# Expert products of a mixture-of-experts trunk in plain fp32 on four 32-column tiles, with a ring of fourteen raw panels

## The chip, the cores and the metric

The kernel runs on one core of a Trainium2 chip. The metric is the device time of one execution in microseconds (us). Three executions of the kernel before were timed; their median is what the forecast is compared with.

## The reference

The program is a trunk of two layers over 256 tokens of width 1024, all in fp32. Each layer is a token mixer (four parallel branches, then two projections) and a channel mixer, each with a residual addition. The channel mixer is a dense SwiGLU in layer 0 and a choice of 2 of 8 experts in layer 1; a final RMSNorm follows. The part that the change touches is the expert layer:

```python
def swiglu(h, wg, wu, wd):
    return (jax.nn.silu(h @ wg) * (h @ wu)) @ wd
def moe_swiglu(h, router, wg, wu, wd):
    logits = (h @ router).astype(jnp.float32)
    top_val, top_idx = lax.top_k(logits, TOP_K)
    probs = jax.nn.softmax(top_val, axis=-1)
    ...
    for e in range(N_EXPERTS):
        out = out + combine[..., e:e + 1] * swiglu(h, wg[e], wu[e], wd[e]).astype(jnp.float32)
```

Each expert has two 1024 x 3584 matrices and one 3584 x 1024 matrix, 44.04 MB together; eight experts are 352.3 MB. On the inputs of this case the reference's router gives the experts 56, 56, 62, 66, 69, 57, 71 and 75 tokens.

## The kernel before, in words

**Panels.** Every weight comes through a ring as a panel of 128 partitions x 2048 fp32 (1.05 MB), brought by two 512 KB DMAs on SyncE's (SP's) queue; `raw_in[slot]` counts them in. The ring has six places: three in `raw_ring`, three in `arena` (`raw`, L174 to L177). TensorE (PE) does not read the raw panel. ScalarE (ACT) copies it, rounded to fp32r, into `hi_ring` (`to_hi`, L558 to L562); VectorE (DVE) writes the rest, raw minus hi, into `lo_ring` (`to_lo`, L1581 to L1584); both rings have three places. A product is then three fp32r products, hi by lo, lo by hi and hi by hi, added up in PSUM (`split_mm`, L1002 to L1006).

**An expert.** Each of the eight experts takes its tokens in a slot of up to 128 tokens; an expert with more would get further slots, each a whole pass over that expert's weights. The first expert's tokens are gathered by products with a matrix of picks (`gather_first`). Those of later experts are fetched by the GpSimd engine (POOL) with an indirect DMA of 128 rows of 4 KB (`fetch`, L507 to L513) and turned by eight transposes on PE (`turn_rows`, L1472). A pass has seven steps of 512 hidden columns. A step takes four panels of the gate and up matrices (`exp_up`, L1483 to L1493: 16 split products of 128x512) and two panels of the down matrix for the hidden columns of the step before (`exp_down`, L1501 to L1514: 8 split products of 128x512): 72 fp32r products of 512 columns. Between them ACT applies silu (`exp_silu`, L924 to L927), DVE multiplies, PE turns the hidden block by four transposes (`exp_turn`, L1495 to L1499), and ACT and DVE split it into hi and lo (`exp_hid_hi`, L929; `exp_hid_lo`, L2190 to L2193). So there are 42 panels an expert and 336 in all. When an expert is through, DVE scales its output by the routing weights and POOL adds the rows into `sums` in DRAM by an indirect DMA (`put`, L515 to L522). The last expert's output is instead split and scattered by products on PE (`scatter`, L1540), added to x, which POOL has loaded from `sums` (L545), and normed and stored.

**What sets the order.** Every engine runs a list written out by hand; loops run over experts 1 to 7. SP issues panels in the order of their use, and before panel p it waits until DVE has split panel p - 5 (L409):

```python
sp.wait_ge(lo_ready, p - (FRING - 1))
sp.dma_start(v[:, 0:h, :], src[:, 0:h, :]).then_inc(raw_in[slot], 16)
sp.dma_start(v[:, h:2 * h, :], src[:, h:2 * h, :]).then_inc(raw_in[slot], 16)
```

ACT waits for the panel and for the place in `hi_ring` that PE must have left (`panel_used`, L561), DVE waits for ACT, PE waits for DVE (`exp_weights`, L1480). POOL's list is: keep the rows of the normed x and of x in DRAM (L502 to L505, `rows_kept`), then for each expert fetch the next rows and put the rows of the one before. Elsewhere in the program two product forms are used that bear on the change: plain fp32 products that read unsplit operands at L1311, and products with a narrow output, two 64-column tiles at L1296 and L1297 and four 32-row tiles at L1179.

Of the kernel before, what the change touches and what calls it, by code (L numbers as in the profile page):

```python
# [54 lines left out]
EXTRA = 3  # L55
SLOTS = NE + EXTRA + 1

# [32 lines left out]
for _n, _w in (("ident", 128), ("tri", 128), ("ones", 128), ("strict", 128),  # L90
               ("swap", 128), ("cosq", 256), ("sinq", 256), ("cosi", 256), ("sini", 256), ("iota", 128),
               ("invcnt", 64), ("far", 256), ("causal", 128), ("rev8", 8), ("iota8", 8), ("rep4", 128), ("place", 4)):
# [16 lines left out]
A_END = A_CUM + 256  # L109
# [3 lines left out]
A_ROWS, A_OUT = 7680, 8704  # L113
A_PICKS = A_OUT
# [3 lines left out]
def build(nc, x_d, gains_d, gcols_d, consts_d, params_d, w_in, w_br, w_out, fg, fu, fd, mg, mu, md, out_d, rows_d, sum_d, cums_d):  # L118
# [3 lines left out]
    with ctx:  # L122
# [7 lines left out]
        hi_ring = sb("hi_ring", [128, HRING, PANEL], f32r)  # L130
        lo_ring = sb("lo_ring", [128, HRING, PANEL], f32r)
# [5 lines left out]
        hid_hi = sb("hid_hi", [128, EXP_F], f32r)  # L137
        hid_lo = sb("hid_lo", [128, EXP_F], f32r)
        pick = sb("pick", [128, NB, 128], f32r)
# [13 lines left out]
        place_out = sb("place_out", [128, 1], mybir.dt.uint32)  # L153
        pairs = [ctx.enter_context(nc.psum_tensor(f"pair{i}", [128, 1024], f32)) for i in range(2)]
# [18 lines left out]

        def raw(slot):  # L174
            if slot < MRING:
                return raw_ring[:, slot * PANEL:(slot + 1) * PANEL]
            return arena[:, A_RAW + (slot - MRING) * PANEL:A_RAW + (slot - MRING + 1) * PANEL]  # L177
# [7 lines left out]
        raw_in = [sem(f"raw_in{i}") for i in range(FRING)]  # L185
# [5 lines left out]
        names = ["squared", "meaned", "rooted", "normed", "x_summed", "out_block", "gathered_half", "hx_hi_half", "hx_lo_half", "dense_part", "x_in1", "first_gain", "zeros_set", "first_hi", "first_lo", "turned", "hT_hi_done", "hT_lo_done",  # L191
                 "ki_turned", "ki_copied", "roped", "k_swapped", "k_copied", "indexed", "relued", "scored",
                 "masked", "glued", "conved", "ln_summed", "centred", "ln_squared", "ln_varied", "ln_rooted",
                 "ln_scaled", "pooled", "pool_mixed", "branch_f", "branch_hi", "branch_lo", "merged_done",
# [3 lines left out]
                 "acol_read", "cum_done", "cum_copied", "arow_read", "decay_exp", "mixm_done", "y_done", "y_read",  # L198
                 "gated", "rms_squared", "rms_summed", "rms_rooted", "merge_read", "out_read",
                 "gu_silu", "hid_done", "hid_hi_done", "hid_lo_done", "hid_turned", "down_done", "down_read",  # L200
# [57 lines left out]
        def exp_at(n, k):  # L258

            return k if isinstance(n, int) and n == 0 else 6 * n - 2 + k  # L260
# [2118 lines left out]
```

## Time and profile before

| what | value |
|---|---|
| time, median of 3 runs | 1787.58 us (1786.74 to 1787.98) |
| profiled execution, span | 1784.6 us |
| PE, PE weight loads, DVE, ACT, POOL busy | 98%, 83%, 83%, 64%, 5% |
| DMA over the span | 499.96 MB, mean 280 GB/s |
| of these, SP's queue q1 | 479.66 MB |
| expert panels within them | 336 of 1.05 MB, 352.3 MB |

The profiled execution has no time of its own beside its span; the median lies 3.0 us above that span. Busy shares are of the span. PE busy is modelled from pipelined products: products that overlap each count with their whole length, so a PE that is busy all the time need not be at its peak. The DMA share is the packet time of the core's 16 DMA engines, and overlapping packets can carry it somewhat over 1.

### The profile page before, as it was taken

To read this page: it belongs to the slowest core of one execution; us is meant where nothing else is said; L and a number is where in the kernel's file an instruction comes from. 1 tells how busy PE (TensorE), PEld (TensorE's weight loads), DVE (VectorE), ACT (ScalarE), POOL (GpSimd) and SP (SyncE) were. 2 spreads that over 40 slices of the span, in tenths; PEclk is the share of its full clock that TensorE was granted. 3 is DMA by queue.
4 is the path that set the end of the run, shared out by engine and by line. 5 is a ranking of instruction groups with operands and counts; after the bars stand their busy time and mean duration, and the time that the engine had idled before them with its cause. 6 is when DMAs were issued, how large, how long until landed. Compare 5 with 4: busy or idle time off the path is not lost.

```text
span 1784.6 us, 25322 instructions
## 1 busy us (share of the span) xinstructions
PE 1740.4 (98%) x9235; PEld 1472.8 (83%) x9235; DVE 1485.7 (83%) x1503; ACT 1148.2 (64%) x997; POOL 83.4 (5%) x99
## 2 busy tenths in 40 slices
PE   8999999999999989999999999999999999999997
PEld 8987777999999867777888888888888888888886
DVE  7998886544479988868879889898898898988987
ACT  5466664434354667646767777777777777777775
POOL 0200000000002000000010000000000000000000
PEclk9999999999999999999999999999999999999999
DMA  7644546655256445468989999999999999999994
GB/s 258 209 163 143 167 142 218 209 189 186 82 172 197 166 142 166 142 237 311 369 311 367 394 375 381 394 361 390 383 370 395 375 376 395 358 395 379 372 395 173
DMA packets 243720, 499.96 MB, mean 280 GB/s; under 512 B 20608, under 2 KB 53392, under 8 KB 243520
## 3 DMA queue, kind: packets, MB, share of 16 engines
q1 hardware_dynamic: 237648, 479.66, 74.7%
q0 software_dynamic: 6000, 19.34, 3.7%
q8 instruction: 45, 0.74, 0.2%
q14 instruction: 27, 0.22, 0.0%
HBM read 488.96 MB, written 7.88 MB: 278 GB/s over the span
## 4 chain that ended last, share of the span: by engine, by line
PE 78%; DVE 15%; ACT 4%; issue 2%; DMA 0%; SPq 0%; DVEq 0%; ACTq 0%
PE pair L1005 55%; PE aux L1005 20%; DVE lo_ring L1583 5%; PE pair L1498 1%; ACT hi_ring L562 1%; DVE arena L1701 1%; DVE arena L1827 1%; DVE arena L1841 1%; DVE small L1840 0%; DVE arena L1871 0%; PE aux L1475 0%; DVE mrg L1806 0%; DVE arena L1772 0%; DMA raw_ring<-in_w_in 0%; PE aux L1468 0%
## 5 line engine op out<-in xcount | busy, mean ns | idle before, releaser
L1583 DVE TENSOR_TENSOR lo_ring<-raw_ring,hi_ring 128x2048 fp32r<-128x2048 f32 (+1 forms) x275 | 621.3, 2262 | 114.9 <-ACT hi_ring L562 113.4
L562 ACT ACTIVATE hi_ring<-raw_ring 128x2048 fp32r<-128x2048 f32 (+1 forms) x275 | 520.7, 1895 | 239.2 <-PE pair L1005 164.6
L1583 DVE TENSOR_TENSOR lo_ring<-arena,hi_ring 128x2048 fp32r<-128x2048 f32 x183 | 418.3, 2289 | 76.1 <-ACT hi_ring L562 75.5
L1005 PE MATMUL pair<-lo_ring,hT_hi 128*128 128x512 f32 x1152 | 457.5, 397 | 6.1 <-DVE lo_ring L1583 4.4
L1005 PE MATMUL pair<-hi_ring,hT_hi 128*128 128x512 f32 x1152 | 449.1, 390 | 0.0
L1005 PE MATMUL pair<-hi_ring,hT_lo 128*128 128x512 f32 x1152 | 448.8, 390 | 0.0
L562 ACT ACTIVATE hi_ring<-arena 128x2048 fp32r<-128x2048 f32 x183 | 351.1, 1923 | 138.0 <-PE pair L1005 72.8
L1005 PEld LDWEIGHTS pair<-lo_ring,hT_hi 128*128 128x128 f32 x1152 | 216.3, 188 | 56.4 <-DVE lo_ring L1583 6.4
L1005 PEld LDWEIGHTS pair<-hi_ring,hT_hi 128*128 128x128 f32 x1152 | 216.2, 188 | 46.2
L1005 PEld LDWEIGHTS pair<-hi_ring,hT_lo 128*128 128x128 f32 x1152 | 216.5, 188 | 42.2
L1005 PE MATMUL pair<-hT_lo,hi_ring 128*128 128x256 f32 (+1 forms) x848 | 240.3, 283 | 3.5 <-DVE hT_lo L1624 3.5
L1005 PE MATMUL pair<-hT_hi,lo_ring 128*128 128x256 f32 (+1 forms) x848 | 239.8, 283 | 0.0
L1005 PE MATMUL pair<-hT_hi,hi_ring 128*128 128x256 f32 (+1 forms) x848 | 239.8, 283 | 0.0
L1005 PE MATMUL aux<-lo_ring,hid_hi 128*128 128x512 f32 x448 | 176.5, 394 | 1.0 <-DVE lo_ring L1583 0.7
L1005 PE MATMUL aux<-hi_ring,hid_hi 128*128 128x512 f32 x448 | 175.3, 391 | 0.0
L1005 PE MATMUL aux<-hi_ring,hid_lo 128*128 128x512 f32 x448 | 175.1, 391 | 0.0
L1005 PEld LDWEIGHTS pair<-hT_lo,hi_ring 128*128 128x128 f32 (+1 forms) x848 | 161.6, 191 | 5.0 <-DVE lo_ring L1672 3.0
L1005 PEld LDWEIGHTS pair<-hT_hi,lo_ring 128*128 128x128 f32 (+1 forms) x848 | 161.6, 191 | 0.4
L1005 PEld LDWEIGHTS pair<-hT_hi,hi_ring 128*128 128x128 f32 (+1 forms) x848 | 161.6, 191 | 0.0
L1005 PEld LDWEIGHTS aux<-lo_ring,hid_hi 128*128 128x128 f32 x448 | 84.6, 189 | 19.9 <-issue 2.0
L1005 PEld LDWEIGHTS aux<-hi_ring,hid_hi 128*128 128x128 f32 x448 | 84.5, 189 | 17.8
L1005 PEld LDWEIGHTS aux<-hi_ring,hid_lo 128*128 128x128 f32 x448 | 84.7, 189 | 17.3
(323 smaller groups left out, 1663.2 us busy)
## 6 DMA issues: line engine op xcount, KB each, us to landing
raw_ring<-in_mu SPq DMA_DIRECT2D x222, 512.0 KB, 5.9
arena<-in_mg SPq DMA_DIRECT2D x220, 512.0 KB, 6.1
raw_ring<-in_w_in SPq DMA_DIRECT2D x120, 512.0 KB, 4.4
arena<-in_md SPq DMA_DIRECT2D x114, 512.0 KB, 6.0
raw_ring<-in_md SPq DMA_DIRECT2D x110, 512.0 KB
raw_ring<-in_w_br SPq DMA_DIRECT2D x32, 512.0 KB, 4.4
raw_ring<-in_w_out SPq DMA_DIRECT2D x16, 512.0 KB, 4.7
raw_ring<-in_fg SPq DMA_DIRECT2D x12, 512.0 KB, 6.5
```

Of the source, the lines that this page charges most:

```text
L562: nc.scalar.activation(hi_ring[:, h, 0:cols], raw(slot)[:, 0:cols], ACT.Copy).then_inc(hi_ready, 1)
L1005: ins = pe.matmul(out, l, r, start=first and n == 0, stop=last and n == 2, skip_group_check=True)
L1498: ins = pe.transpose(pairs[1][:, k * 128:(k + 1) * 128], ar(A_HID + k * 128, 128), C("ident"))
L1583: nc.vector.tensor_tensor(lo_ring[:, h, 0:cols], raw(slot)[:, 0:cols], hi_ring[:, h, 0:cols].bitcast(f32), ALU.subtract).then_inc(lo_ready, 1)
L1701: ins = nc.vector.scalar_tensor_tensor(dst, src, W("conv_dw", g * CONV_W + t), dst, ALU.mult, ALU.add)
L1827: ins = nc.vector.scalar_tensor_tensor(sc, ar(A_P + h * w, w), ar(A_MISC + 8 * b + h, 1), consts[:, far - w:far] if h == 0 else sc, ALU.mu ...
L1841: link(nc.vector.match_replace(sc, best, sc, TAKEN))
```

## The change

In the expert layer alone, the split into hi and lo is removed, and PE reads the raw panels in plain fp32. A slot holds up to 96 tokens where it held 128 (an expert can now have up to two extra slots, and the tables of the routing grow for that). For each 128-deep slice of a panel, PE issues three rounds of four products. The four products of a round lie in four 32-column tiles of the array, each with a stationary block of 128 x 32 tokens and 256 moving columns. Tiles 0 to 2 hold the three token blocks of 32 and take chunk r of the weight columns in round r; tile 3 takes token block r with the fourth chunk. So a step is 12 slices of 12 products: 144 products in 36 rounds. The accumulators are 768 columns of `pairs[0]` (gate and up) and of `aux` (down); in partitions 96 to 127 lies the fourth chunk.

The ring has fourteen panels: three in `raw_ring`, four in `arena`, one in the memory of x (slot 8, after `rows_kept`), and six in what were the hi and lo rings. SP waits before panel p for PE's use of panel p - 13; a gate and up panel now holds 256 rows of both matrices. PE waits for `raw_in` itself. The hidden block and the gathered rows are turned by DVE in 32x32 blocks: 16 instructions a step in place of PE's four transposes, and 12 an expert in place of PE's eight; a copy on ACT (`hx_copy`) follows the latter. ACT's silu and DVE's product cover 384 columns where they covered 512. An expert's output is copied by ACT from PSUM (`out_copy`), three DMAs of 32 rows x 1 KB on POOL's queue (`relay`) move the fourth chunk to its rows, and ACT scales it (`out_scale`), where DVE did one scaling. `fetch` and `put` move 96 rows. POOL's load of x at the end waits until PE has used slot 8 for the last time, panel 330 of 336. After the last expert the output is split in two parts (512 and 256 columns), SP relays its fourth chunk by six small DMAs, and the scatter runs in four parts, of which the last waits for them. On ACT and DVE the two early splits of the first two expert panels go too.

The diff, cut to its core:

```diff
@@ sizes
-EXTRA = 3
+XRING = 14
+X_SLOT = 8
+TILE = 32
+TILES = 4
+CAP = 96
+EXTRA = 5
@@ SP
+            def exp_free(j, s, k):
+                p = exp_at(j, s, k)
+                if isinstance(p, int) and p == MRING + 4:
+                    sp.wait_ge(panel_used, EXP_BASE)
+                if isinstance(p, int) and p == X_SLOT:
+                    sp.wait_ge(rows_kept, 64)
+                if not (isinstance(p, int) and p < XRING):
+                    sp.wait_ge(panel_used, p + (EXP_BASE - (XRING - 1)))
+                return raw(exp_slot(j, s, k)), raw_in[exp_slot(j, s, k)]
-            def exp_up(n, e, s):
-                for w, k0 in ((mg, 0), (mu, 2)):
-                    for kh in range(2):
-                        exp_panel(n, k0 + kh, w[bass.ds(e, 1), kh * 512:(kh + 1) * 512, s * EXP_F:(s + 1) * EXP_F]
-                                  .rearrange("a (k p) n -> p (a k) n", p=128), EXP_F)
+            def exp_up(j, e, s):
+                for k in range(4):
+                    panel, landed = exp_free(j, s, k)
+                    v = panel.rearrange("p (k g n) -> p k g n", k=2, g=2)
+                    for g, w in enumerate((mg, mu)):
+                        sp.dma_start(v[:, :, g, :], w[bass.ds(e, 1), k * 256:(k + 1) * 256, s * EXP_F:(s + 1) * EXP_F]
+                                     .rearrange("a (k p) n -> p (a k) n", p=128)).then_inc(landed, 16)
...
+            for t in range(TILES - 1):
+                sp.wait_ge(S["oe_lo_done"], t // 2 + 1)
+                for part in (oe_hi, oe_lo):
+                    v = part.bitcast(f32)
+                    sp.dma_start(v[t * TILE:(t + 1) * TILE, 768:1024], v[CAP:128, t * 256:(t + 1) * 256]).then_inc(last_relaid, 16)
@@ POOL
+            def relay(j):
+                pool.wait_ge(S["out_copied"], j + 1)
+                pool.sem_inc(pool_ready, 1)
+                for t in range(TILES - 1):
+                    pool.dma_start(arena[t * TILE:(t + 1) * TILE, X_OUT + 768:X_OUT + 1024],
+                                   arena[CAP:128, X_OUT + t * 256:X_OUT + (t + 1) * 256]).then_inc(relaid, 16)
...
+                relay(j - 1)
...
+            pool.wait_ge(panel_used, EXP_PANELS * m + (EXP_BASE + EXP_PANELS * NE - XRING + X_SLOT + 1))
             pool.sem_inc(pool_ready, 1)
             pool.dma_start(x[:, :, :], sum_d[0:T, :].rearrange("(b p) d -> p b d", p=128)).then_inc(sums_in, 16)
@@ ACT
             def expert(j, first=False):
                 for s in range(EXP_STEPS):
-                    n = j * EXP_STEPS + s
-                    if not (first and s == 0):
-                        exp_hi(n, 0)
-                        exp_hi(n, 1)
-                    exp_hi(n, 2)
...
+                    if s == 1 and not first:
+                        out_copy(j - 1)
+                    exp_silu(j, s)
+                    if s == 3 and not first:
+                        out_scale(j - 1)
+                hx_copy(j + 1)
@@ PE
+            def exp_up(j, s):
...
+                pe.wait_ge(S["hid_done"], j * EXP_STEPS + (DENSE_STEPS + s))
                 for k in range(KT):
...
+                    if k % 2 == 0:
+                        pe.wait_ge(*exp_in(j, s, k // 2))
+                    v = raw(exp_slot(j, s, k // 2)).rearrange("p (k g c n) -> p k g c n", k=2, g=2, n=128)[:, k % 2, :, :, :]
+                    for r in range(TILES - 1):
+                        for c in range(TILES):
+                            t, chunk = (c, r) if c < TILES - 1 else (r, TILES - 1)
+                            ins = pe.matmul(pairs[0][c * TILE:(c + 1) * TILE, r * 256:(r + 1) * 256],
+                                            hx[:, k, t * TILE:(t + 1) * TILE], v[:, :, chunk, :],
+                                            start=(k == 0 and r != 1), stop=(k == KT - 1), skip_group_check=True)
+                    if k % 2:
                         ins.then_inc(panel_used, 1)
...
             def expert(j, first=False):
...
                 for s in range(EXP_STEPS):
...
-                    n = j * EXP_STEPS + s
-                    exp_up(n, first and s == 0)
+                    exp_up(j, s)
...
-                    if s == 5:
-                        turn_rows(j + 1)
                     if s == 1 and not first:
-                        pe.wait_ge(S["out_scaled"], j)
+                        pe.wait_ge(S["out_copied"], j)
                     if s:
-                        exp_down(n, 4, s - 1)
+                        exp_down(j, s, 4, s - 1)
                     elif not first:
-                        exp_down(n, 4, EXP_STEPS - 1)
-                    exp_turn(n)
+                        exp_down(j, 0, 4, EXP_STEPS - 1)
@@ DVE
+            def exp_turn(j, s):
+                dve.wait_ge(S["hid_done"], j * EXP_STEPS + (DENSE_STEPS + s + 1))
+                if not opening(j, s):
+                    dve.wait_ge(panel_used, exp_at(j, s, 5) + (EXP_BASE + 1))
+                for c in range(TILES):
+                    for f in range(TILES):
...
+                        ins = nc.vector.transpose(out, src[:, :, f * TILE:(f + 1) * TILE])
+                ins.then_inc(S["hid_turned"], 1)
...
             def expert(j, first=False):
                 for s in range(EXP_STEPS):
...
+                    if s == EXP_STEPS - 1:
+                        turn_rows(j + 1)
+                    exp_hid(j, s)
+                    exp_turn(j, s)
```

## Rows read from the trace of the kernel before

**Rows 1.** The page's first part and the 40 slices of the span, DMA rate.

```profile
span 1784.6 us, 25322 instructions
...
PE 1740.4 (98%) x9235; PEld 1472.8 (83%) x9235; DVE 1485.7 (83%) x1503; ACT 1148.2 (64%) x997; POOL 83.4 (5%) x99
...
GB/s 258 209 163 143 167 142 218 209 189 186 82 172 197 166 142 166 142 237 311 369 311 367 394 375 381 394 361 390 383 370 395 375 376 395 358 395 379 372 395 173
```

**Rows 2.** The page's chain of work that ended last, by engine.

```profile
PE 78%; DVE 15%; ACT 4%; issue 2%; DMA 0%; SPq 0%; DVEq 0%; ACTq 0%
```

**Rows 3.** Silu of the expert steps, all 56 instructions (L927).

```profile
L927 ACT ACTIVATE arena<-pair x56: 569/575/598, 818.2 to 1756.5; 128x512 f32<-128x512 f32 x56
```

**Rows 4.** Windows: stretch, busy by engine, PE clock, DMA share, GB/s.

```profile
1180.00:1300.00 120.00, 120.00 (x549) 99.40 (x548) 107.15 (x60) 89.84 (x59) 6.49 (x4) 1.00 1.03 381
```

**Rows 5.** Timeline of PE: split products of an expert step (start, us).

```profile
1177.66 0.39 PE L1005 MATMUL pair<-lo_ring,hT_hi 128*128 128x512 f32 x1
...
1180.16 0.39 PE L1005 MATMUL pair<-hi_ring,hT_hi 128*128 128x512 f32 x1
```

**Rows 6.** Groups of instructions in 830 to 1757 us: one half of the lo splits.

```profile
L1583 DVE TENSOR_TENSOR lo_ring<-raw_ring,hi_ring 128x2048 fp32r<-128x2048 f32 x164 | 375.2, 2292 | 52.1 <-ACT hi_ring L562 51.4
```

**Rows 7.** Waits of SP's queue: us in total, times, longest.

```profile
SPq L410 <- DVE lo_ring L1583: 601.5, 328, 17.1
```

**Rows 8.** Timeline of PE: four plain fp32 products of 256 columns, and the next.

```profile
747.42 1.89 PE L1311 MATMUL pair<-arena,consts 128*128 128x256 f32 x8
748.96 0.58 PE L1005 MATMUL pair<-lo_ring,hT_hi 128*128 128x512 f32 x1
```

**Rows 9.** Timeline of PE: pairs of 64-column tiles, fp32, and the next product.

```profile
741.00 0.66 PE L1296 MATMUL aux<-arena 128*64 128x256 f32 x4
741.48 0.40 PE L1297 MATMUL aux<-arena 128*64 128x128 f32 x4
741.80 0.50 PE L1005 MATMUL pair<-lo_ring,hT_hi 128*128 128x512 f32 x1
```

**Rows 10.** Timeline of PE: eight fp32 products in four 32-row tiles.

```profile
635.01 1.15 PE L1179 MATMUL aux<-arena 32*128 32x256 f32 x16
```

**Rows 11.** Windows, columns as in rows 4: transfers with and without indirect ones, and the end.

```profile
1080.00:1092.00 12.00, 12.00 (x56) 9.95 (x56) 11.05 (x6) 8.54 (x6) 1.32 (x1) 1.00 1.04 351
...
1120.00:1140.00 20.00, 20.00 (x94) 16.56 (x93) 17.72 (x10) 14.91 (x10) 0.00 (x0) 1.00 1.04 397
...
1580.00:1600.00 20.00, 20.00 (x92) 16.53 (x91) 17.65 (x10) 14.93 (x11) 0.00 (x0) 1.00 1.04 394
...
1758.00:1774.00 16.00, 14.50 (x65) 11.12 (x63) 11.30 (x10) 9.18 (x10) 0.00 (x0) 1.00 0.08 30
```

**Rows 12.** Timeline of SP's queue: the fourteenth expert DMA issue and the next.

```profile
791.25 1.23 SPq L411 DMA_DIRECT2D raw_ring<-in_mu  x1
809.61 0.37 SPq L410 DMA_DIRECT2D raw_ring<-in_mu  x1
```

**Rows 13.** Timeline of POOL: the last of the four DMAs that keep rows.

```profile
798.58 0.55 POOL L505 DMA_DIRECT2D sums<-x  x1
```

**Rows 14.** DMA issues: times, KB each, median us from issue to landing; code queue.

```profile
q8 instruction: 45, 0.74, 0.2%
...
x<-sums POOLq DMA_DIRECT2D x1, 1024.0 KB, 8.9
...
sums<-x POOLq DMA_DIRECT2D x1, 512.0 KB, 13.2
...
arena<-arena POOLq DMA_DIRECT2D x16, 12.0 KB, 3.9
arena<-rows,place_in POOLq DMA_INDIRECT x8, 7.7
sums<-arena,place_out POOLq DMA_INDIRECT x7, 10.6
```

**Rows 15.** Chain that ended last, 1760 to 1785 us: PE's last expert products.

```profile
1770.81 3.05 PE aux L1005 x12
```

More of the change, by code:

```diff
@@ L229, in build @@
             else:
-                EXP_USE0 = list(uses)
+                EXP_USE0 = list(uses) + [0] * (XRING - FRING)
         MREADY = [{}, {}]
@@ L919, in exp_hi @@
-            def exp_hi(n, k):
-                slot = exp_slot(n, k)
-                to_hi(EXP_BASE + exp_at(n, k), slot, EXP_USE0[slot] + exp_use(n, k), PANEL, (EXP_BASE + exp_at(1, k) if not
-                      (isinstance(n, int) and n == 0) else EXP_BASE + k) % HRING)
-            def exp_silu(n):
-                act.wait_ge(panel_used, EXP_BASE + exp_at(n, 1) + 1)
-                act.wait_ge(S["hid_done"], DENSE_STEPS + n)
-                nc.scalar.activation(ar(A_SG, EXP_F), pairs[0][:, 0:EXP_F], ACT.Silu).then_inc(S["gu_silu"], 1)
@@ new lines, in exp_down @@
+            def exp_down(j, s0, k0, s, parts=False):
+                pe.wait_ge(S["hid_turned"], j * EXP_STEPS + s0)
+                for f in range(EXP_F // 128):
+                    if f % 2 == 0:
+                        pe.wait_ge(*exp_in(j, s0, k0 + f // 2))
+                    v = raw(exp_slot(j, s0, k0 + f // 2)).rearrange("p (k n) -> p k n", n=D)[:, f % 2, :]
+                    for r in range(TILES - 1):
+                        for c in range(TILES):
+                            t, chunk = (c, r) if c < TILES - 1 else (r, TILES - 1)
+                            o = X_HIDT + f * CAP + t * TILE
+                            ins = pe.matmul(aux[c * TILE:(c + 1) * TILE, r * 256:(r + 1) * 256], ar(o, TILE),
+                                            v[:, chunk * 256:(chunk + 1) * 256], start=(s == 0 and f == 0 and r != 1),
+                                            stop=(s == EXP_STEPS - 1 and f == 3), skip_group_check=True)
+                        if parts and f == 3 and r:
+                            ins.then_inc(S["part_down"], 1)
+                    if f % 2 and not (parts and f == 3):
+                        ins.then_inc(panel_used, 1)
@@ L1551, in _ @@
-            hxh = hT_hi[:, 0:4, :].rearrange("p k t -> p (k t)")
-            hxl = hT_lo[:, 0:4, :].rearrange("p k t -> p (k t)")
-            oeh = hT_hi[:, 4:8, :].rearrange("p k t -> p (k t)")
-            oel = hT_lo[:, 4:8, :].rearrange("p k t -> p (k t)")
+                for part in range(4):
+                    if part < 3:
+                        pe.wait_ge(S["oe_lo_done"], part // 2 + 1)
+                    else:
+                        pe.wait_ge(last_relaid, 96)
+                    o = part * 256
+                    for b in range(NB):
+                        out = aux[:, 1024 + o:1280 + o] if b == 0 else pairs[0][:, o:o + 256]
+                        for n, src in enumerate((oe_lo, oe_hi)):
+                            ins = pe.matmul(out, pickT[0:CAP, b, :], src[0:CAP, o:o + 256], start=(n == 0 and part % 2 == 0),
+                                            stop=(n == 1), skip_group_check=True)
+                        if part % 2:
+                            ins.then_inc(S["scattered"], 1)
```

408 lines of the change are left out of this document (176 added, 232 removed).

## The prediction

> **What bounds the kernel now.** I read the page's first part and slices, then the chain of waits, then windows, then the timeline of the expert stage. The page shows a PE busy 98% of 1784.6 us, with transfers at 311 to 395 GB/s in the second half [rows 1]. The chain is PE for 78% and DVE for 15% [rows 2]. The expert stage runs from the first expert product at about 812 to the last at 1773.9 [rows 15]: more than half of the time. Its 56 silus, 8 experts of 7 steps, stand from 818.2 to 1756.5 [rows 3], so a step takes 938.3/55 = 17.06 us. In it PE is busy 120.00 us of 120.00 [rows 4]; the reader must not take that for a peak, but the pace agrees: between the starts of 12 split products lie 2.50 us, 0.227 each [rows 5], so a step's 72 take 16.34, and the four transposes and the joints make up the rest. DVE has 2.29 us for each lo split [rows 6], six a step, 13.8 of 17.06: close behind, not the bound. SP waits 601.5 us for lo splits, 328 times, once for each panel after the eighth [rows 7]. So PE holds back the splits and these hold back the transfers.
>
> The second thing to see is how little room the transfers have. Their share is 1.03 already and they move 381 GB/s [rows 4]; where no indirect transfer lies among them 394 to 397 [rows 11]. Six panels a step are 6.29 MB; at 396 GB/s that is 15.9 us. So freeing PE can bring a step from 17.06 to about 16, not further.
>
> **PE after.** A step is 36 rounds. A plain fp32 product of 256 columns is recorded as two halves. Eight halves end 1.89 us after the first start; with the last as long as the 0.39 of a split product [rows 5], seven spacings make 1.50, 0.214 each, so 0.43 a product. The next product starts 1.54 us after the first, 0.385 each [rows 8]: the lower reading. Whether products in column tiles run at the same time is shown for two tiles of 64 columns: two products of 256 columns take 0.48 us from the first start to the next pair's, one alone 0.43, and two pairs of 256 and 128 columns take 0.80 in all, where in a row they would take 3 x 0.43 = 1.29 [rows 9]. Four row tiles bring eight products in 1.15 us where 3.4 would be needed one by one [rows 10]. Four column tiles with four different moving operands are not shown. Bounds for a round: 0.385, or 0.533 if each round paid its fill as these two pairs did (0.80/1.5). I take 0.43, since a round follows 35 others and the 0.48 holds a fresh start: 36 x 0.43 = 15.5 us a step, 108.4 an expert, and nothing else is left on PE: the turns go to DVE. Silu, product and turn lie beside PE's next products: PE has the down half of the step before (12 rounds, 5.2 us) between the end of up and the next up, and ACT's silu took 0.57 us for 512 columns [rows 3], now 384. If that cover went, each step would pay silu and product, about 1 us. DVE's 16 turns have the next up half, 10.3 us, and its 2.29 us splits are gone.
>
> **The transfers after.** Today 7 panels are issued before the stage (the fourteenth DMA at 791.25), and the next waits until 809.61 [rows 12]. After, panel 7 follows at once and panel 8 waits for `rows_kept`: the last of POOL's four DMAs is issued at 798.58 and lands 13.2 us later [rows 13, 14], at 811.8. I let the stream run from 814 with 328 panels left, 343.9 MB. At 396 GB/s [rows 11]: 868.5 us. Beside them lie the indirect transfers. Around a put the rate is 351 instead of 397 over 12 us [rows 11], 1.4 us lost, and its own 0.52 MB take 1.3; a fetch has its 1.3: 4.0 an expert, with 96 rows of 128 it is 3.0, seven times 21. Relays: 0.1 MB an expert, 2 us in all. Code: PE's expert body grows from 7 x 160 to 7 x 144 x 4 recorded instructions, 3.6 times, and the code queue moved 0.74 MB today [rows 14]; an estimate of three times that again, 2 MB, is 5 us. The stream ends at 814 + 868.5 + 21 + 2 + 5 = 1710.5. PE at 108.4 an expert keeps up with transfers at about 114, so only the last panel lies behind it: landing 2, then half a panel's wait and products, 2.6: 1715.1. SP's wait for p - 13 has only later panels behind it, in order of use; with fourteen places it ends long before the transfer's turn. In the hidden case, PE late, it is what holds the queue.
>
> **POOL, ACT, the tail.** POOL's relay stands ahead of put; fetch stands ahead of both, so the next rows come first. ACT's `out_scale` in step 3 waits for the relay, and behind it stands the silu of step 4; the relay starts in step 1, so it has two steps, 31 us, for an issue and 3.9 of landing [rows 14]. The indirect put takes 10.6 to land and a fetch 7.7 [rows 14], with most of an expert's time for either. POOL's load of x waits for panel 330; nothing stands behind it on POOL. Six panels are some 15 us of PE, the load takes 8.9 [rows 14], so it is in before the first addition; its 1 MB falls after most panels have landed. If it were late, its cost would be bounded by those 8.9 us. The first expert's tables have 16 links where there were 8, beside its first up products; I cost them at nothing, and at 2 us if they delay the first hidden block. The tail took 10.7 us from PE's last product (1770.81 + 3.05) to 1784.6 [rows 1, 15]. The output's fourth chunk now goes through six DMAs first: 0 if the other three parts of the scatter cover them, at most the 3.9 of the nearest row [rows 14]; I take 4 whole, as the covering products are short. Tail 14.7.
>
> **The sum.** 1715.1 + 14.7 = 1729.8 as a span. The median lies 3.0 above the profiled span, so 1732.8: a gain of 55 us or 3%. Token counts of 56 to 75 stay under 96, so there is no ninth pass.
>
> **A rule that speaks against it.** The rows show 44.04 MB an expert moved in 119.4 us and stretches at 397 GB/s [rows 3, 11]. The Trainium skill, "TensorE: Matmul & The Clock Gate", Part 3, gives three column tiles of 32 a measured speedup of 2.38, not three. By that, four tiles would give 3.17, a step 144 x 0.43/3.17 = 19.5 us and a total near 1920 (an estimate from that page), which is rival A below; the page's model puts this loss in the fill and start of a single pack, which the pairs of rows 9 also show and a running row of rounds need not repeat.
>
> **Rivals.**
>
> *A: the tiles do not run freely beside each other* (slower). Place: PE, each round. It decides at 17.06/36 = 0.474 us a round, which the pairs' 0.48 [rows 9] just passes. At 0.48 the stage takes 56 x 17.3 = 968: 812 + 968 + 14.7 + 3 = 1797. At 0.533: 36 x 0.533 = 19.2 a step, 1075, so 1905. It can also come from issue: a round has 16 recorded instructions (4 tiles, two halves, each a load and a product), 27 ns each at 0.43; the nearest row has 32 in 1.15 us, 36 ns [rows 10], which would be 0.575 a round and 1989. For it: no row has four column tiles, or recorded instructions that dense over a longer time. Against: in rows 9 and 10 the time is that of the columns and one fill; nothing there waits for issue. 0.14.
>
> *B: the transfers go no faster than in a long window of today*, 381 over all bytes [rows 4]. 343.9 + 7 x 0.8 MB at 381 are 917, relays and code 7, landing and last products 4.6: 814 + 917 + 7 + 4.6 + 14.7 + 3 = 1760. For it: the share is above 1 with today's short ring already. Against: today's mean is held down by SP's waits. 0.16.
>
> *C: the transfers are the bound already* and PE only looks busy: then an expert stays at 119.4 less the 1 us of fewer rows, 7 us less in all, and the tail takes 4 back: 1785. For it: share 1.03 in every window. Against: SP's 601.5 us on DVE [rows 7] and the rates of rows 11; PE runs through without a pause at 0.227 a product, which no late transfer would allow. 0.05.
>
> *D: the change doesn't do what it says*, further slots because of the cap of 96: each is 42 panels, 111 us. Excluded by the counts of tokens. 0.01.
>
> *E: PE alone sets the end*: 812 + 868 + 14.7 + 3 = 1698. The panels would have to come in 868 less the 28 of fetches, puts, relays and code, at 409 GB/s, 3% over the best of rows 11. It is the low end of the main case.
>
> **Numbers.** Main case (with E) 0.64 from 1698 to 1750, likeliest 1733. B 0.16, C 0.05, A and D 0.15. The range that leaves out no more than 2 in 10 runs from 1700 to 1788: main case, B and most of C. A measurement can tell about 0.2%, 3.6 us, from no change. Faster by more than that: main, B and a part of C, 0.82; the same: C and the edge of A, 0.04; slower: 0.14.
>
> **What would show it.** In the profile after: rounds whose starts lie 0.43 us apart and the four products of one within some tens of ns; PE waiting for `raw_in` rather than for DVE, idle some 5% of the stage; SP seldom waiting on `panel_used` except in bursts; DMA near 396 GB/s from 814 to 1710; step about 16 us; DVE and ACT mostly idle in the stage. It is wrong if SP waits most of the stage on `panel_used` while PE is never without a panel (A), or if DMA's share stays over 1 with less than 385 GB/s (B), or if the tail from the last product exceeds 15 us.

## The result and the profile after

The changed kernel takes 1775.24 us (median of 4 runs, 1774.80 to 1776.26) where the kernel before takes 1787.51: a ratio of 0.9932, 95% interval 0.9920 to 0.9944, 0.7% faster. The forecast was 1733 us, so the sign was right and the size was not: 12 us came of 55.

The page after, its first part, the rate of the transfers in 40 slices, the code queue and the chain:

```profile
span 1773.5 us, 48458 instructions
...
PE 1689.9 (95%) x21059; PEld 1196.5 (67%) x21059; DVE 955.3 (54%) x2102; ACT 488.2 (28%) x619; POOL 66.8 (4%) x120
...
GB/s 255 202 155 142 173 161 179 228 180 181 119 136 195 163 156 165 153 162 369 392 387 384 386 384 387 382 378 380 381 385 381 380 385 382 378 379 378 385 383 168
...
q8 instruction: 177, 2.90, 0.7%
...
PE 80%; DVE 13%; issue 3%; ACT 2%; DMA 1%; SPq 0%; DVEq 0%; ACTq 0%
```

Beside [rows 1, 2]: DVE and ACT are relieved as the diff says, and the transfers gain little (once they run steadily, 378 to 392 GB/s in the slices where 358 to 395 stood). "issue" in the chain has grown from 2% to 3%, and the code queue from 45 packets to 177 [rows 14]. PE's timeline and its waits say what that is.

Timeline of PE after, first inside a step, then at the end of expert 1; below it ACT's silu (L965) ahead of that place and the two behind it:

```profile
1199.80 4.50 PE L1524 MATMUL pair<-late_ring,hx 128*32 128x256 f32 x80
...
1039.76 0.82 PE L1541 MATMUL aux<-late_ring,arena 128*32 128x256 f32 x12
1046.34 7.77 PE L1524 MATMUL pair<-late_ring,hx 128*32 128x256 f32 x96 [5.76 <-issue]
```

```profile
1035.55 0.49 ACT L965 ACTIVATE arena<-pair 128x384 f32<-128x384 f32 x1 [15.05 <-PE pair L1524]
...
1059.44 0.49 ACT L965 ACTIVATE arena<-pair 128x384 f32<-128x384 f32 x1 [22.67 <-PE pair L1524]
...
1074.98 0.49 ACT L965 ACTIVATE arena<-pair 128x384 f32<-128x384 f32 x1 [9.54 <-PE pair L1524]
```

Eighty recorded halves are twenty sets of four tiles. Less the length of the last (0.39) they start 4.11/19 = 0.216 us apart: the pace of one full-array product's halves [rows 8]. So four column tiles really run beside each other, 0.43 us a round. But ahead of 1046.34, behind the last down product of expert 1, PE stands still for 5.76 us and no engine releases it.

All waits of PE from 818 to 1745 us after (us in total, times, longest), and windows around one such pause (1274.7 to 1281.2) and behind it (columns as in rows 4):

```profile
PE pair L1524 <- issue: 36.9, 7, 6.5
PE pair L1524 <- DVE arena L2218: 1.2, 1, 1.2
```

```profile
1268.00:1272.00 4.00, 4.00 (x80) 2.39 (x76) 2.01 (x5) 1.22 (x2) 1.15 (x2) 1.00 1.04 390
...
1274.70:1281.20 6.50, 0.37 (x5) 0.00 (x0) 4.31 (x16) 0.00 (x0) 0.00 (x0) 0.90 1.04 332
1281.20:1283.00 1.80, 1.79 (x20) 0.89 (x24) 0.00 (x0) 0.00 (x0) 0.00 (x0) 0.50 1.02 385
1283.00:1285.00 2.00, 2.00 (x24) 0.91 (x20) 0.00 (x0) 0.00 (x0) 0.00 (x0) 0.50 1.02 378
...
1287.00:1289.00 2.00, 2.00 (x44) 1.16 (x40) 0.00 (x0) 0.00 (x0) 0.00 (x0) 1.00 1.04 383
```

The granted clock is 1.00 (2.4 GHz) before the pause, 0.50 (1.2 GHz) behind it and 1.00 again by 1287. So one pause costs more than its 6.1 us: a step with it takes some 24.3 us from silu to silu (23.9 to 24.9), the others 15.54, but for two in the first expert. There are six such steps, one at each jump back of PE's loop; together they cost about 6 x 8.8 = 53 us. For a panel PE does not wait once.

Waits of SP's queue after, beside [rows 7], and a long window:

```profile
SPq L458 <- DMA sums<-x: 19.8, 1, 19.8
SPq L448 <- PE pair L1524: 11.3, 7, 3.7
```

```profile
1000.00:1600.00 600.00, 569.57 (x10316) 323.24 (x10312) 199.91 (x667) 30.54 (x51) 22.13 (x35) 0.97 1.04 382
```

SP hardly waits for free places: its rows for PE in the expert stage, four at L448 and L458, sum to 23 us, where 601.5 us of waits for lo splits stood. The queue is seldom short of places and still moves no more than 382 GB/s, at a share of 1.04. So two limits lie close together: PE with its pauses, which sets the time here, and the transfers.

### The profile page after: what moved, and what is told of

It reads as the page before. It is cut to its first block, busy times and chain, and to the rows that moved or that the text cites. A ratio compares the mean times of both kernels' runs of the same rounds, so it can differ in the third digit from the quotient of the medians.

```text
span 1773.5 us, 48458 instructions
## 1 busy us (share of the span) xinstructions
PE 1689.9 (95%) x21059; PEld 1196.5 (67%) x21059; DVE 955.3 (54%) x2102; ACT 488.2 (28%) x619; POOL 66.8 (4%) x120
## 4 chain that ended last, share of the span: by engine, by line
PE 80%; DVE 13%; issue 3%; ACT 2%; DMA 1%; SPq 0%; DVEq 0%; ACTq 0%
PE pair L1524 34%; PE pair L1041 24%; PE aux L1541 17%; DVE lo_ring L1612 4%; PE aux L1041 3%; DVE arena L1730 1%; ACT hi_ring L612 1%; DVE arena L1870 1%; DVE arena L1856 1%; DVE small L1869 1%; DMA raw_ring<-in_w_in 0%; DVE arena L1801 0%; PE aux L1504 0%; PE aux L1285 0%; DVE arena L1749 0%
## 5 line engine op out<-in xcount | busy, mean ns | idle before, releaser
L2234 DVE STREAM_TRANSPOSE arena<-arena 32x96 f32<-32x96 f32 x896 | 241.7, 270 | 241.1 <-PE aux L1541 229.9
L1524 PE MATMUL pair<-late_ring,hx 128*32 128x256 f32 x4512 | 269.3, 393 | 37.0 <-issue 36.9
L1612 DVE TENSOR_TENSOR lo_ring<-raw_ring,hi_ring 128x2048 fp32r<-128x2048 f32 (+2 forms) x107 | 237.0, 2215 | 59.2 <-ACT hi_ring L612 58.4
L965 ACT ACTIVATE arena<-pair 128x384 f32<-128x384 f32 x56 | 27.5, 490 | 843.3 <-PE pair L1524 843.3
L1524 PEld LDWEIGHTS pair<-late_ring,hx 128*32 128x32 f32 x4512 | 146.2, 114 | 151.5 <-issue 55.3
L612 ACT ACTIVATE hi_ring<-raw_ring 128x2048 fp32r<-128x2048 f32 (+2 forms) x107 | 198.1, 1855 | 107.2 <-PE pair L1041 77.5
L1524 PE MATMUL pair<-arena,hx 128*32 128x256 f32 x3120 | 176.6, 379 | 1.2 <-DVE arena L2218 1.2
L1541 PE MATMUL aux<-late_ring,arena 128*32 128x256 f32 x2400 | 141.2, 386 | 0.0
L1041 PE MATMUL pair<-lo_ring,hT_hi 128*128 128x512 f32 x256 | 104.8, 409 | 3.9 <-DVE lo_ring L1612 2.8
L1041 PE MATMUL pair<-hi_ring,hT_lo 128*128 128x512 f32 x256 | 101.4, 396 | 0.0
L1041 PE MATMUL pair<-hi_ring,hT_hi 128*128 128x512 f32 x256 | 101.4, 396 | 0.0
```

The costliest lines, as they stand in the source:

```text
L612: nc.scalar.activation(hi_ring[:, h, 0:cols], raw(slot)[:, 0:cols], ACT.Copy).then_inc(hi_ready, 1)
L965: nc.scalar.activation(ar3(X_SG, 3, 128), gate_up[:, :, 0, :], ACT.Silu).then_inc(S["gu_silu"], 1)
L1041: ins = pe.matmul(out, l, r, start=first and n == 0, stop=last and n == 2, skip_group_check=True)
L1524: ins = pe.matmul(pairs[0][c * TILE:(c + 1) * TILE, r * 256:(r + 1) * 256], hx[:, k, t * TILE:(t + 1) * TILE], v[:, :, chunk, :], start=(k ...
L1541: ins = pe.matmul(aux[c * TILE:(c + 1) * TILE, r * 256:(r + 1) * 256], ar(o, TILE), v[:, chunk * 256:(chunk + 1) * 256], start=(s == 0 and ...
L1612: nc.vector.tensor_tensor(lo_ring[:, h, 0:cols], raw(slot)[:, 0:cols], hi_ring[:, h, 0:cols].bitcast(f32), ALU.subtract).then_inc(lo_ready, 1)
```

## The experiments

**Is it the jump? e1_unrolled, e3_half_bytes, e14_thin_loop, e4_before_thrice.**

```diff
 # e1_unrolled, on PE alone
-            with pe.Fori(1, NE) as j:
-                expert(j)
+            for j in range(1, NE):
+                expert(j)
```

> The changed kernel with PE's loop over experts 1 to 7 written out. Theory J (each jump back in PE's loop of 4032 recorded instructions waits about 6.3 us for code that is not at hand, and half the clock for some 5 us behind it; 6 jumps of 8.6 us): the six pauses vanish, all steps at 15.54 us. If the transfers can then give 396 GB/s: 1775 - 52 = 1723. Theory J with transfers as the next bound (theory T: they cannot pass some 382 to 386 GB/s of all bytes): 1741 to 1752, and PE waits for raw panels late in the stage. Rival W (the pauses at the end of an expert are waits for the turned rows, the copied rows or the hidden block): pauses stay, 1775.

Measured: 1771.91 us, ratio 0.9917 (0.9901 to 0.9934). The pauses are gone and the clock stays at 1.00 in the window below, but only 3.3 us came back, so little that the two intervals overlap. The code queue moved 2.67 MB in place of 2.90: nearly the same code, without a pause. A window and the waits of PE's weight loads in e1:

```profile
1180.00:1300.00 120.00, 113.75 (x2049) 70.59 (x2045) 39.80 (x132) 6.50 (x11) 4.42 (x7) 1.00 1.04 381
```

```profile
PEld pair L1524 <- DMA late_ring<-in_mu: 40.6, 53, 2.4
PEld aux L1541 <- issue: 19.1, 57, 1.6
PEld pair L1524 <- DMA arena<-in_mu: 15.5, 30, 1.8
```

PE now waits for panels, at 381 GB/s. The pauses go with the jump, as theory J has it, and the transfers are the next limit; T's 1741 to 1752 was about 20 us or more too low.

```diff
 # e3_half_bytes, as it stands behind the first fourteen panels; the loop is kept
-sp.dma_start(v[:, :, g, :], w[..., k * 256:(k + 1) * 256, ...])
+sp.dma_start(v[:, 0:1, g, :], w[..., k * 256:k * 256 + 128, ...])
-sp.dma_start(v[:, k:k + 1, :], src[:, k:k + 1, :])
+sp.dma_start(v[:, k:k + 1, 0:512], src[:, k:k + 1, 0:512])
```

> The changed kernel, loop kept, but after the first fourteen panels each expert DMA brings half of its bytes, over all 128 partitions (one of two 128-row slices of gate and up, half of the columns of down; the other half of each panel stays stale). Transfers then have twice the time they need. Theory J1 (the code for a jump queues behind the panels' packets): the pauses shrink from 6.1 us to 3 or less with little of the slower clock, total 1735 to 1750. Theory J2 (a pause of fixed length): six pauses of 6 us as before; PE alone sets the time, 1770 to 1775. If both, pauses and transfers, held the changed kernel by turns (theory T), PE's steps stay at 15.54 in either case.

Measured: 1757.25 us (two runs, 1753.65 and 1760.85), 18 below the changed kernel. Waits of PE, and one window:

```profile
PE pair L1530 <- issue: 24.8, 6, 4.4
```

```profile
1180.00:1300.00 120.00, 116.28 (x2108) 70.56 (x2100) 40.67 (x136) 6.01 (x10) 4.56 (x8) 0.97 0.66 202
```

With a DMA share of 0.66 the six pauses are still there, 4.1 us each in place of 6.1: between J1 and J2. The steps with a pause take 20.9 to 22.6 us, the others 15.54 as before. That fits a fetch of code of which a part stands behind the panels' packets and the larger part does not.

```diff
 # e14_thin_loop (and e2, e6, e8 with e1's edit): fewer rounds
-                    for r in range(TILES - 1):
+                    for r in range(TILES - 1 if k in (0, KT - 1) else 1):
...
-                    for r in range(TILES - 1):
+                    for r in range(TILES - 1 if f in (0, 3) else 1):
```

> The changed kernel with its loop over experts on PE kept, and only 16 of a step's 36 rounds issued, as in e2_thin_unrolled (products left out): the loop's body is 1792 recorded instructions in place of 4032. Transfers set the time, so a pause at a jump can only be seen in the trace of PE. Theory J by size (a body that is long enough is not kept, so the jump waits for code; e4's body of 3360 gave a pause of 2.0 us at its one jump back): pauses behind the last down product of experts 1 to 6 of 2 us or more, put down to issue, and the code queue moves some 1.75 MB as in e2. Theory J by the kind of instructions or waits alone: the same. If 1792 is short enough to be kept: the code queue stays near 1.0 MB and no pause is put down to issue at the jumps. Time near 1762 in each case.

Measured: 1765.11 us, one run; the code queue moved 1.98 MB. Timeline of PE behind the last down products of experts 1 and 2:

```profile
1035.54 3.63 PE L1524 MATMUL pair<-late_ring,hx 128*32 128x256 f32 x31 [5.83 <-issue]
...
1154.22 3.63 PE L1524 MATMUL pair<-late_ring,hx 128*32 128x256 f32 x31 [6.54 <-issue]
```

A body of 1792 recorded instructions pauses as long as one of 4032, at all six jumps (5.8 to 6.5 us, and a second pause of 1.7 to 2.0 some 5.6 us on), though PE also waits for panels here. In the kernel before, with 1120, PE waits 0.3 us in all from 825 to 1760, and none of it is put down to issue.

```diff
 # e4_before_thrice, the kernel before
-            with pe.Fori(1, NE) as j:
-                expert(j)
+            expert(1)
+            with pe.Fori(1, 3) as i:
+                for a in range(3):
+                    expert(3 * i + (a - 1))
```

> The kernel before with PE's loop over the experts turned twice over three experts each (3360 recorded instructions a round, in place of seven turns of 1120); same products. Theory J: at the one jump back, between experts 4 and 5, a pause of 4 to 7 us and half the clock for some us behind it, which before has nowhere: 6 to 9 us slower, if the transfers cannot make it up: 1794 to 1797. Rival (the pause belongs to the fp32 tiles, their waits or the DVE turns): no pause, 1787.5.

Measured: 1791.46 us (10 runs), ratio 1.0026 (1.0016 to 1.0035), 4.8 us slower. At its one jump back PE's idle time is 2.0 us, which the profile puts down to a lo split, and no slower clock follows; the step there takes 19.04 us from silu to silu, its neighbours 16.79. DVE is at lo splits all through the pause. The code queue moved 1.20 MB in place of 0.74. So the sign is that of theory J and the size is not: a long body alone does not make a jump cost 8.8 us, and which difference between the two loops does was not tried. What the rest of the 4.8 us is, the profiled run (span 1786.8) does not show.

**The transfers alone. e2_thin_unrolled, e6_thin_few_rows, e8_thin_long_rows, e5_half_unrolled.**

> As e1_unrolled, but only 16 of a step's 36 rounds are issued (two of three rounds left out in six of eight up slices and two of four down slices), so PE needs about 7 us a step and all panels still come. The transfers alone set the time. Theory T: 343.9 MB and the indirect ones at 382 to 386 GB/s of all bytes end near 1725 to 1735; total 1735 to 1748, equal to e1_unrolled within 6. If transfers reach 396 for the panels: 1710 + 20 = 1730 or below.

Measured: 1762.34 us, above the range of either theory. PE issues 16 rounds a step where 36 stood, and the whole gain is 10 us on e1: the transfers are a floor by themselves.

```diff
 # e6_thin_few_rows, on e2: fetch and put
-place_in[0:CAP, :], ... place_out[0:CAP, :]
+place_in[0:8, :], ... place_out[0:8, :]
 # e8_thin_long_rows, on e2: gate and up panels
-                    for g, w in enumerate((mg, mu)):
-                        sp.dma_start(v[:, :, g, :], w[..., s * EXP_F:(s + 1) * EXP_F] ...
+                    r = (4 * s + k) % 14 * 256
+                    src = md[bass.ds(e, 1), r:r + 256, :].rearrange("a (k p) n -> p (a k) n", p=128)
+                    for g in range(2):
+                        sp.dma_start(v[:, g:g + 1, :], src[:, g:g + 1, :]).then_inc(landed, 16)
```

> As e2_thin_unrolled, and each indirect fetch and put moves 8 rows in place of 96 (the other rows are neither fetched nor added). Transfers alone set the time, 1762 in e2. By the prediction's price (3.0 us an expert, 21 in all) it should fall by 19, to 1743. By the trace of e2 the indirect queue holds the 16 engines for 34 us of the stage, relays among them: fall of 25 to 30, 1732 to 1737. If the indirect transfers lie beside the panels' at no cost: 1762.

Measured: 1738.29 us, 24.1 below e2 for 88 of 96 rows, so 26 for all. The relays are still there.

> As e2_thin_unrolled, and the four gate and up panels of a step are brought from the down matrix, in rows of 4 KB in place of 2 KB; the same bytes, other weights. If the panels' rate depends on the length of the rows (then the prediction's 396 GB/s was of a mix that the stage does not have): 15 to 30 us faster than e2_thin_unrolled, 1732 to 1747. If the rate is the same for both: 1762 within 4.

Measured: 1731.08 us, 31.3 below e2. Windows of 600 us of the stage, in e2, e6 and e8:

```profile
1000.00:1600.00 600.00, 412.52 (x5728) 195.77 (x5728) 199.32 (x665) 30.56 (x51) 22.17 (x35) 0.85 1.04 386
```

```profile
1000.00:1600.00 600.00, 424.09 (x5900) 201.18 (x5896) 211.11 (x700) 31.75 (x53) 22.45 (x37) 0.85 1.04 390
```

```profile
1000.00:1600.00 600.00, 414.95 (x5928) 197.39 (x5924) 211.61 (x701) 31.78 (x53) 23.32 (x37) 0.88 1.03 400
```

At shares of 1.04, 1.04 and 1.03 the engines move 386 GB/s, 390 with hardly any indirect rows, and 400 when all panels come in rows of 4 KB. e8 also reads another matrix, and the same rows of it more than once; e11 below tells the length of the rows from that.

```diff
 # e5_half_unrolled, on e1, behind the first fourteen panels
-sp.dma_start(v[:, :, g, :], w[...])
+sp.dma_start(v[0:64, :, g, :], w[...][0:64, :, :])
```

> As e1_unrolled, and after the first fourteen panels each expert DMA brings 64 of 128 partitions, so half the bytes (the products then read stale weights in the other half). PE alone sets the pace. Theory J with T: no pauses, PE floor 818.4 + 56 x 15.54 + 1.6 + 8.2 (index products and clock behind them in the first expert) + 7 (exit) + tail 15.4 = 1721 span, 1723 in all, and e1_unrolled is slower than this by 18 to 29. Theory J without T: e1_unrolled and this agree within 4. Rival W: about 1775, pauses stay.

Measured: 1777.51 us; the run did not do what it was made for. Half of the partitions is half of the bytes, but not half of the engines' time:

```profile
1180.00:1300.00 120.00, 115.12 (x2084) 70.63 (x2077) 40.16 (x134) 6.01 (x10) 4.43 (x7) 0.99 1.02 201
```

201 GB/s at a share of 1.02, against e3's 202 at 0.66. So it says nothing of PE's floor.

**The parts of the change. e9_ring7, e12_rings_first.**

```diff
 # e9_ring7
-XRING = 14
+XRING = 7
...
-            pool.wait_ge(panel_used, EXP_PANELS * m + (EXP_BASE + EXP_PANELS * NE - XRING + X_SLOT + 1))
-            pool.sem_inc(pool_ready, 1)
```

> The changed kernel with a ring of 7 raw panels in place of 14 (three in raw_ring, four in arena; x and the former split rings hold none; POOL's last load of x no longer waits for a panel). Theory T: transfers are the bound but for the pauses; with 7 places a pause of PE of 8.6 us stops them, so six pauses come back in part: 1780 to 1800. If the ring's depth brings nothing, because PE's pauses alone set the time: 1773 to 1778. If the pauses grow with the queue that stands before the code fetch, they get shorter here (4 us) and the time could even fall to 1765.

Measured: 1788.74 us, ratio to the kernel before 1.0005 (0.9996 to 1.0015). With seven places the change brings nothing: ahead of gate and up panels SP waits 163.3 us for `exp_up`'s products, and the pauses (37.0 us in 7) are no shorter. The ring of fourteen is worth 13.5 us: with it SP waited 23 us for PE in the whole stage, and the transfers ran on through the pauses (share 1.04 from 1274.7 to 1281.2).

```diff
 # e12_rings_first: only the place of the allocation
         raw_ring = sb("raw_ring", [128, MRING * PANEL])
+        with nc.sbuf_tensor("hi_ring", ...) as hi_ring, nc.sbuf_tensor("lo_ring", ...) as lo_ring:
+            pass
+        late_ring = sb("late_ring", [128, 2 * HRING, PANEL])
```

> The changed kernel, the memory of the former split rings allocated behind raw_ring, where before had them, in place of last; nothing else. In the changed kernel the part ahead of the experts, which the change does not touch, ran 6.6 us longer than before's, split products starting 0.233 apart in places where before had 0.227. If the addresses of the operands do that: 5 to 7 us faster than the changed kernel, 1768 to 1770, and the first expert product at 812. If not: 1775.

Measured: 1768.40 us, ratio 0.9892 (0.9876 to 0.9909): 6.8 below the changed kernel. Silu of the expert steps, in the changed kernel and in e12:

```profile
L965 ACT ACTIVATE arena<-pair x56: 490/490/491, 829.0 to 1740.8; 128x384 f32<-128x384 f32 x56
```

```profile
L965 ACT ACTIVATE arena<-pair x56: 490/490/493, 823.9 to 1734.3; 128x384 f32<-128x384 f32 x56
```

The stage starts 5.1 us earlier; split products that started 0.233 apart in the changed kernel stand at 0.227 again.

**Towards a faster kernel. e10_combined, e11_long_rows, e13_long_rows_rings_first, e15_no_skip.**

```diff
 # e10_combined, on e1
-X_SLOT = 8
+X_SLOT = 10
...
-                            o = X_HIDT + f * CAP + t * TILE
+                            o = hidT(s) + f * CAP + t * TILE
...
-            turn_pick()
             exp_down(m + NE, 0, 0, EXP_STEPS - 1, True)
+            turn_pick()
```

> As e1_unrolled, with three small edits: x takes slot 10 in place of 8 (two more panels are issued before the wait for the kept rows, at 797 to 820, when transfers stand still), two places for the turned hidden block (the last turn of 16 instructions, 4.5 us, no longer waits for the down products before it), and the last pick is turned behind the last down products. Theory T: transfers end some 5 us earlier and the tail is 4 to 5 us shorter: 1771.9 - 9 = 1763, 1760 to 1766. Rival (PE's own steps set the time): only the tail counts, 1767.

Measured: 1772.19 us: nothing against e1. The chain at the end:

```profile
1742.82 5.18 issue
1748.00 6.70 PE aux L1546 x88
```

The turn of the hidden block is off the path, and under it lay another pause of issue: PE jumps over the block for extra slots that this input does not enter. The gain went into a stall that had been covered.

```diff
 # e11_long_rows, on e10: steps two by two
+UNITS = ((0, 1), (2, 3), (4, 5), (6,))
...
+                c0, n = UNITS[s][0] * EXP_F, len(UNITS[s])
+                d = 3 - n
...
+                        sp.dma_start(v[:, :, g, :], w[bass.ds(e, 1), k * d * 128:(k + 1) * d * 128, c0:c0 + n * EXP_F]
```

> As e10_combined, and steps 0 to 5 of an expert go two by two: a gate and up panel holds 128 rows of both matrices with 1024 columns, in rows of 4 KB (24 of 28 such panels an expert; the last step keeps 2 KB), PE adds the two steps up in pairs[0] and pairs[1]. Same products, same bytes. By e8 (31 us for 28 of 28 panels) transfers alone would fall by 27 from e2's 1762, less 9 as in e10: 1726; PE alone needs 818.4 + 870 + 10 + 1 + 15 = 1714. With some loss between the two: 1728 to 1742. If the rate is not a matter of row length but of what e8 read: as e10, 1763.

Measured: 1747.65 us, ratio 0.9780 (0.9764 to 0.9796), 24.5 below e10: of the 27 that e8 promised nearly all, though from e10's real 1772 and not from its forecast 1763. Here the weights are the right ones, so it is the length of the rows that counts.

> e11_long_rows with the allocation of e12_rings_first. If the addresses matter: 5 to 7 us below e11_long_rows; if not, equal within 2.

Measured: 1743.90 us, ratio 0.9754 (0.9738 to 0.9771): 3.8 less, between the two expectations. Of this kernel, the slices of the transfers, and PE at its end:

```profile
GB/s 260 195 166 148 168 148 169 250 178 185 119 138 185 179 154 152 155 123 372 408 402 392 401 392 405 386 403 404 374 405 383 397 405 372 405 404 379 406 383 155
```

```profile
1707.57 2.80 PE L1558 MATMUL aux<-late_ring,arena 128*32 128x256 f32 x48
1716.11 1.48 PE L1558 MATMUL aux<-late_ring,arena 128*32 128x256 f32 x9 [5.74 <-issue]
1718.84 7.27 PE L1558 MATMUL aux<-late_ring,arena 128*32 128x256 f32 x87 [1.25 <-issue]
```

```diff
 # e15_no_skip, on e13, PE alone
-            with pe.If(m > 0):
-                with pe.Fori(NE, m + NE) as j:
-                    expert(j)
```

> e13_long_rows_rings_first without PE's block for extra slots behind expert 7 (a loop body that these inputs, with at most 75 tokens an expert, never enter; an input with an expert over 96 tokens would not be computed). Theory J: the pause of 5.7 us behind expert 7's last down product, put down to issue, and the slower clock of the last products behind it are the price of the jump over that block; both go: 1743.9 - 8 = 1736, 1734 to 1739. Rival (the pause is a wait for the count of extra slots or for the last hidden block): it stays, 1744.

Measured: 1734.17 us, ratio 0.9705 (0.9688 to 0.9721), 9.7 below e13. PE at its end:

```profile
1699.29 5.39 PE L1558 MATMUL aux<-late_ring,arena 128*32 128x256 f32 x96
1704.47 2.80 PE L1558 MATMUL aux<-x,arena 128*32 128x256 f32 x48
1707.06 7.98 PE L1558 MATMUL aux<-late_ring,arena 128*32 128x256 f32 x144
```

The last 288 recorded products of the experts follow each other without a gap, and the wait for the count of extra slots is still in the list. The pause was the jump's. e15 computes only inputs without extra slots; e13 computes them all and is the fastest such kernel, 2.5% below the kernel before and 1.8% below the changed one.

## Why the prediction was wrong

**Four tiles beside each other: right.** A round takes 0.43 us and a step 15.54, as taken; rival A fell. The measured 0.216 between sets of four starts goes against the figure of 2.38 for three tiles in the Trainium skill, "TensorE: Matmul & The Clock Gate", Part 3, as soon as rounds follow each other: the measurement decides, four tiles do the work of four here.

**"Nothing else is left on PE": the step that failed first.** The growth of the code was seen, 3.6 times, and priced at 5 us of transfer. It should have been priced as a wait of PE at each jump: six times 8.8 us in the loop, and one more behind expert 7, which e15 shows at 9.7 (in the changed kernel DVE's last turn lay over it, as e10 shows). From 818.41 to 1758.07 PE's expert products take 939.7 us where rival E had 868. That the pauses are the jumps' is shown by e1 and e15, in which they go with the jump; that PE waits for code there is argued from the code queue's bytes, from e14 and from e3, where fewer panels shorten it. The Trainium skill, "Runtime: NRT & Kernel Launch", Instruction fetch mechanics, has the rule: a taken branch to code outside the window at hand waits for a DMA of that code; it puts the window at two pages, the refills at 16 KiB or 256 instructions, and PE's instruction memory at 2048 instructions. The trace agrees in that packets of code are 2.90 MB/177 = 16.4 KB each and that bodies of 1792 and 4032 recorded instructions pause. It differs if the two pages are two such refills, 512 instructions: the body of 1120 shows no such pause, and the measurement decides.

**The transfers: the term mis-sized.** Forecast was an end of the stream at 1710.5. With PE out of the way (e2) the total is 1762.3 against 1732.8: 29.5 us too low, and three things make up most of it. The stage's panels go at the mean of long windows, 386 GB/s of all bytes, not the mix of 393 that 396 and the priced rest amount to (343.9 MB of panels, with fetches, puts, relays and code some 352, in 896.5 us): 352/386 is 912, 16 us more. The windows of 20 us were picked for having no indirect transfer; but e6, with hardly any indirect rows, holds 390 over 600 us, so 396 was a short stretch's rate. The indirect transfers cost 26 (e6), where 21 were priced. And the start: the kept rows' last DMA was issued at 805.26, about 6.7 us later than in [rows 13], as the part ahead of the experts was slower, so SP went on at 819.75 and not at 814. Of this late start, e12 gives 6.8 back by the place of an allocation alone; the diff moves those tensors, and the prediction costed that at nothing. The three overlap, so they need not add up exactly. Rival B's 1760 is close to what e2 measured, and its sign came up in the changed kernel (382 GB/s at 1.04), but there PE set the time.

**How the two meet.** In the changed kernel PE sets the time: it never waits for a panel, and what its steps take beyond their rounds are the pauses and the slower clock behind them. e3 says the same, with shorter pauses and 18 us less. With the pauses gone (e1) the transfers set it, 3.3 us lower. So taking one limit away gained almost nothing; both had to go: e13 and e15 do that, with faster transfers and without the loop's jumps, and reach 1743.9 and 1734.2. e1 lies 10 us above e2, at 383 GB/s from 1000 to 1600 us where e2 moves 386; why the stream is slower beside a PE with all of its work, no run shows.

**Where the gain came from.** The silus of the changed kernel span 911.8 us, those of before 938.3 [rows 3]. Of the 26.5 us between them 21.0 lie ahead of the fourteenth silu, in the first two experts. From there to the last silu before takes 710.8 us, the changed kernel 705.3, e2 706.4 and e1 702.0: a steady expert gains next to nothing. The 17.06 us a step of the prediction could not show this: it is an average that holds one long step of the first expert, 25.4 us:

```profile
887.64 6.67 PE L1468 MATMUL aux<-arena 128*128 128x3 f32 x48
```

Behind these index products the granted clock is 0.66 from 895 to 900, and the share of the transfers falls to 0.22. In the changed kernel the same work still holds PE for some 8 us, which the sum left out, but the transfers go on beside it (share 1.05 from 896 to 902). An expert of before, from silu to silu seven steps on, takes 118.4 to 118.5 us, not the 119.4 of the sum, and e2, bound by transfers, takes 117.7 on average, not 114.

**The ring and the tail.** The ring's depth is worth what was assumed and more: without it the change is nothing (e9). The tail of 14.7 was 15.4, past the 15 that the prediction named as a sign of being wrong, from the last down product's end at 1758.07 in the chain:

```profile
1751.91 6.16 PE aux L1541 x88
...
1762.64 1.85 DMA hT_lo<-hT_lo
```

The relay of the last chunk took what it was given. Rival C was wrong in that the transfers were the bound already: PE waits 0.3 us in all from 825 to 1760 in before. But it was nearly right on the room that was left: DMA's share of 1.03 at 381 GB/s [rows 4] was the warning, and 382 is what the changed kernel moves. The argument against it, SP's 601.5 us of waiting, showed only that SP had no place to issue into, not that the engines had nothing to do.

## What to carry to other kernels

Before a loop's body grows, price the jump: look at the code queue and at idle time put down to issue where the loop turns, and remember the clock behind it; write the loop out where nothing else sets the time just behind it, and look for jumps over code that is not entered. Read the headroom of the transfers from the longest window with a full share, not from the best short one, and the pace of a steady step from steps that are alike, not from an average over all. Ask what would raise the rate at a full share: longer rows did, half of the partitions did the contrary. When two limits lie within 1% of each other, taking one away brings almost nothing, so measure each of them alone first.

## What the runs showed of the hardware that was not expected

- Half the partitions, 64 in place of 128, moved 201 GB/s at a DMA share of 1.02; half the bytes over 128 partitions moved 202 GB/s at a share of 0.66.
- Panels in rows of 4 KB moved at 400 GB/s of all bytes (e8), with rows of 2 KB in four of six panels at 386 (e2), at shares of 1.03 and 1.04.
- Split fp32r products of 512 columns stood 0.233 apart or 0.227 apart by the place of the allocations in memory alone; which address does it was not tried.
- A pause of PE of some 6 us brought the granted clock from 1.00 to 0.50 for about 5 us more.
- A jump back over 1792 or 4032 recorded instructions of short fp32 products left PE idle for 5.8 to 6.5 us, one over 3360 of longer fp32r products for 2.0, one over 1120 of these not at all.
